# Splitting the finalize of the LayerNorm statistics of a hybrid decoder's mixer into parts between other work, and moving one PSUM eviction to VectorE

**Profiler page.** How to read it: one execution, slowest core, us unless ns; L and a number is a source line. 1 busy time by engine, 2 the same in 40 slices (tenths; PEclk the granted TensorE clock), 3 DMA queues, 4 the chain that set the end, 5 groups by cost and what they waited for, 6 DMA issues and landing times.

```text
span 3336.5 us, 45888 instructions; the slowest of 8 cores (3316.7 to 3336.5 us)
## 1 busy us (share of the span) xinstructions
PE 2884.2 (86%) x15608; PEld 1421.8 (43%) x15608; DVE 1438.0 (43%) x2743; ACT 1128.5 (34%) x2438; POOL 239.5 (7%) x341
## 2 busy tenths in 40 slices
PE   2898899998996989975998796999879968959996
PEld 2343343443442434433554353455435524525554
DVE  1423436633225366434223533775242243457724
ACT  1214315522134145313114522564031253146613
POOL 2000010110000101000000000010000000000000
PEclk9899898999998989986999897999979989979998
DMA  7112354543122535444102244244420122424341
GB/s 133 20 21 29 46 65 53 67 63 51 21 29 34 70 45 65 64 86 112 22 14 29 28 57 62 39 53 53 73 49 13 21 29 39 57 48 59 52 58 67
DMA packets 267696, 166.44 MB, mean 50 GB/s; under 512 B 6107, under 2 KB 260059, under 8 KB 267372
## 3 DMA queue, kind: packets, MB, share of 16 engines
q0 software_dynamic: 258176, 130.04, 30.5%
q1 hardware_dynamic: 9292, 33.48, 3.7%
HBM read 280.61 MB, written 16.71 MB: 89 GB/s over the span
## 4 chain that ended last, share of the span: by engine, by line
PE 76%; DVE 10%; ACT 5%; DMA 5%; issue 4%; SPq 1%; ACTq 0%; DVEq 0%; POOLq 0%
PE bank L195 74%; DVE h L411 2%; DVE ft L409 2%; ACT lz L579 1%; PE bank L211 1%; DMA stage<-conv_dw 1%; SPq L233 1%; DVE lnA L560 1%; DMA stage<-x_prompt 1%; DVE ft L575 1%; DVE ft L573 1%; DVE x L1026 1%; DMA y_prompt<-stage 1%; DMA stage<-state_ffn 1%; DMA stage<-state_conv 1%
## 5 line engine op out<-in xcount | busy, mean ns | idle before, releaser
L195 PE MATMUL bank<-h,wslot 128*128 128x512 bf16 (+1 forms) x6720 | 1371.8, 358 | 58.0 <-DVE h L411 44.8
L195 PEld LDWEIGHTS bank<-h,wslot 128*128 128x128 bf16 x6720 | 624.6, 100 | 737.8 <-issue 139.7
L195 PE MATMUL bank<-aext,d 128*128 128x512 bf16 (+2 forms) x2976 | 483.5, 320 | 8.2 <-DVE aext L507 8.2
L794 DVE SCALAR_TENSOR_TENSOR acc<-vext,fw,acc 128x512 f32<-128x512 bf16 (+2 forms) x528 | 315.8, 598 | 203.5 <-ACT acc L781 167.6
L195 PEld LDWEIGHTS bank<-aext,d 128*128 128x128 bf16 x2976 | 239.5, 97 | 247.6 <-issue 13.2
L195 PE MATMUL bank<-act,wslot 128*128 128x512 bf16 (+1 forms) x1760 | 326.5, 348 | 1.4 <-DVE histf L433 1.4
L492 DVE TENSOR_TENSOR d<-identb,cw 128x3968 bf16<-128x3968 bf16 x32 | 137.3, 4291 | 373.7 <-PE bank L195 373.7
L195 PEld LDWEIGHTS bank<-act,wslot 128*128 128x128 bf16 x1760 | 159.5, 98 | 168.4 <-issue 2.7
L211 PE MATMUL bank<-ident,stage 128*128 128x128 f32 (+7 forms) x456 | 74.7, 328 | 161.2 <-DMA stage<-state_ffn 49.1
L521 ACT ACTIVATE cs<-bank,vecs 128x512 bf16<-128x512 f32 (+1 forms) x80 | 50.1, 626 | 436.8 <-PE bank L195 436.8
L778 ACT ACTIVATE vext<-bank 128x512 bf16<-128x512 f32 (+2 forms) x264 | 125.7, 476 | 196.0 <-PE bank L195 188.2
(11 more groups left out here) (115 smaller groups left out, 2311.5 us busy)
## 6 DMA issues: line engine op xcount, KB each, us to landing
wslot<-w_up POOLq DMA_DIRECT2D x88, 512.0 KB, 7.4
wslot<-w_in POOLq DMA_DIRECT2D x80, 512.0 KB, 6.7
wslot<-w_down POOLq DMA_DIRECT2D x32, 512.0 KB, 7.4
wslot<-w_conv_out POOLq DMA_DIRECT2D x16, 512.0 KB, 6.0
wslot<-w_out POOLq DMA_DIRECT2D x16, 512.0 KB, 7.3
y_prompt<-stage SPq DMA_DIRECT2D x15, 512.0 KB
stage<-x_prompt SPq DMA_DIRECT2D x14, 512.0 KB
wslot<-w_down POOLq DMA_DIRECT2D x16, 384.0 KB, 8.3
```

Source lines behind the costliest of these rows:

```text
L195: ins = self.nc.tensor.matmul(m["out"], lhsT=m["lhsT"], rhs=m["rhs"], start=m["start"], stop=m["stop"])
L794: self.emit(self.DVE, lambda: nc.vector.scalar_tensor_tensor(out=pview(aV, seg), in0=ve.rhs(seg, 2 - k), scalar=self.fw[l][:, f, k:k + 1], ...
```

**Timings so far.**

| what | value |
|---|---|
| time before, median of 2 runs (lowest, highest) | 3475.95 us (3336.34, 3615.55) |
| time of the profiled execution | 3338.25 us |
| its span, slowest core (fastest core) | 3336.5 us (3316.7 us) |
| busy of the span: PE, DVE, ACT, POOL | 2884.2, 1438.0, 1128.5, 239.5 us |
| mean granted TensorE clock, all cores | 0.924 to 0.926 of full speed |
| chain that ended last, by engine | PE 76%, DVE 10%, ACT 5%, DMA 5%, issue 4% |

**Reference program.**

```python
z = rmsnorm(x, norm1_g) @ w_in                      # D -> 5D: za, zg, zp, gate_a, gate_b
a = za * jax.nn.sigmoid(zg)
a, new_conv = causal_dwconv(a, prev_conv, conv_dw)  # width 31
a = layernorm(a + conv_b, ln_g, ln_b)               # mean, variance over the 1024 channels
a = jax.nn.silu(a) @ w_conv_out
p, new_pool = multiscale_pool(zp, prev_pool, pos0)  # windows 2/4/8/16 minus the token itself
p = jnp.einsum("btgc,gcd->btgd", p.reshape(b, t, 4, 256), w_pool).reshape(b, t, 1024) * pool_scale
m = jax.nn.sigmoid(gate_a) * a + jax.nn.sigmoid(gate_b) * p
x = x + m @ w_out
```

**Change tried.** The finalize unit of a tile becomes four parts. Part 1 reads the two statistics banks by three ScalarE operations (the square of the mean, and copies of the mean and of the mean square) into SBUF. Part 2 is the subtraction on VectorE, part 3 the square root on ScalarE, part 4 the reciprocal and the product on VectorE, all from SBUF. Part 1 stands where the old unit stood; parts 2 to 4 of a tile are put between the next tile's statistics units (one after every third unit), and those of the last tile between the first apply units (one after every second). Besides, the pooling result is copied from PSUM to `pbuf` by VectorE instead of ScalarE.

```diff
-            def u_ab(t):
+            def ab_parts(t):
                 n = t.n
                 A, AB_ = lnA[t.idx], lnAB[t.idx]
                 Bm, BmB = lnB[t.idx], lnBB[t.idx]
-                self.emit(self.ACT, lambda: nc.scalar.activation(out=f[0][:, 0:n], in_=bM[:, 0:n], func=AF.Square), reads=[bMB], writes=[fB[0]])
-                self.emit(self.DVE, lambda: nc.vector.tensor_tensor(out=f[1][:, 0:n], in0=bQ[:, 0:n], in1=f[0][:, 0:n], op=ALU.subtract),
-                          reads=[bQB, fB[0]], writes=[fB[1]])
-                self.emit(self.ACT, lambda: nc.scalar.activation(out=f[0][:, 0:n], in_=f[1][:, 0:n], func=AF.Sqrt, bias=self.epsc[:, 0:1]),
-                          reads=[fB[1], self.constB], writes=[fB[0]])
-                self.emit(self.DVE, lambda: nc.vector.reciprocal(out=A[:, 0:n], in_=f[0][:, 0:n]), reads=[fB[0]], writes=[AB_])
-                self.emit(self.DVE, lambda: nc.vector.scalar_tensor_tensor(out=Bm[:, 0:n], in0=bM[:, 0:n], scalar=-1.0, in1=A[:, 0:n],
-                                                                           op0=ALU.mult, op1=ALU.mult), reads=[bMB, AB_], writes=[BmB])
+
+                def p1():
+                    self.emit(self.ACT, lambda: nc.scalar.activation(out=A[:, 0:n], in_=bM[:, 0:n], func=AF.Square), reads=[bMB], writes=[AB_])
+                    self.emit(self.ACT, lambda: nc.scalar.activation(out=Bm[:, 0:n], in_=bM[:, 0:n], func=AF.Copy), reads=[bMB], writes=[BmB])
+                    self.emit(self.ACT, lambda: nc.scalar.activation(out=f[0][:, 0:n], in_=bQ[:, 0:n], func=AF.Copy), reads=[bQB], writes=[fB[0]])
+
+                def p2():
+                    self.emit(self.DVE, lambda: nc.vector.tensor_tensor(out=f[0][:, 0:n], in0=f[0][:, 0:n], in1=A[:, 0:n], op=ALU.subtract),
+                              reads=[fB[0], AB_], writes=[fB[0]])
+
+                def p3():
+                    self.emit(self.ACT, lambda: nc.scalar.activation(out=f[0][:, 0:n], in_=f[0][:, 0:n], func=AF.Sqrt, bias=self.epsc[:, 0:1]),
+                              reads=[fB[0], self.constB], writes=[fB[0]])
+
+                def p4():
+                    self.emit(self.DVE, lambda: nc.vector.reciprocal(out=A[:, 0:n], in_=f[0][:, 0:n]), reads=[fB[0]], writes=[AB_])
+                    self.emit(self.DVE, lambda: nc.vector.scalar_tensor_tensor(out=Bm[:, 0:n], in0=Bm[:, 0:n], scalar=-1.0, in1=A[:, 0:n],
+                                                                               op0=ALU.mult, op1=ALU.mult), reads=[BmB, AB_], writes=[BmB])
+                return p1, [p2, p3, p4]
...
+            def weave(units, parts, step=3):
+                out = []
+                parts = list(parts)
+                for i, u_ in enumerate(units):
+                    out.append(u_)
+                    if parts and (i % step == step - 1):
+                        out.append(parts.pop(0))
+                return out + parts
+
             kk = 0
+            carry = []
             for t in G.tiles:
...
-                self.deferq.extend(lagged(F1, F2, 2))
-                self.deferq.append(lambda t=t: u_ab(t))
+                self.deferq.extend(weave(lagged(F1, F2, 2), carry))
+                p1, carry = ab_parts(t)
+                self.deferq.append(p1)
...
-            self.deferq.extend(lagged(F1, F2, 2))
+            ap_units = lagged(F1, F2, 2)
+            if len(G.tiles) == 1:
+                self.deferq.extend(carry + ap_units)
+            else:
+                self.deferq.extend(weave(ap_units, carry, step=2))
...
-                        self.emit(self.ACT, lambda: nc.scalar.activation(out=pbuf[:, cc, t.lo:t.lo + t.n], in_=bk[:, 0:t.n], func=AF.Copy),
+                        self.emit(self.DVE, lambda: nc.vector.tensor_copy(out=pbuf[:, cc, t.lo:t.lo + t.n], in_=bk[:, 0:t.n]),
                                   reads=[bB], writes=[pbufB[cc][t.idx]])
```

**Predicted.** PE was taken to bound the kernel, with only its pooling-stage waits, 100.6 us, able to give time back. 24 + 16 - 5 + 5 = 40 us off 3338 us gives 3298 us, range 3258 to 3334 us.

**After the run.** New time over old: 0.9813, so faster.

The kernel after takes 3275.53 us (median of 11 runs) against 3338.68 us for the kernel before (10 runs). The ratio is 0.9813, 95% interval 0.9802 to 0.9825: 1.87%, about 62 us, faster, which by the 2% bound still counts as the same. The 3475.95 us given for before was the median of two runs, one of them disturbed; the ratios here leave such runs out.

The account below looks back on a forecast made before the run.

Parts of the forecast that it names:

- The early release of the statistics banks: Pooling stage: three ScalarE reads free the statistics banks after 1.8 us, saving about 24 of 26.7 us of PE waits.
- The last tile's finalize: Waits for the pooling result: 5 us gained in each of group 0's two mixers, about 3 in group 1's; 16 us.
- The moved eviction: Pooling eviction, 0.6 us of ScalarE for 0.69 us of VectorE: a cost of 5 us while apply units drain.
- The strongest way to end slower: Evictions and reciprocal queue on VectorE, freed waits return, 80 evictions add 55 us: 3369 us; slower by over 2% 0.03.
- Fewer slow matmuls after stalls: PE in the pooling stage: shorter stalls spare a few slow matmuls after each, about 5 us gained.

**Why the prediction was right, and where its sum was not.**

The prediction said 3298 us, 40 us off, range 3258 to 3334 us; measured were 3275.53 us, 62 us off by the ratio. The direction and the range held, the range in part by luck: 24 us were booked on the early release, which alone gave 5 us or nothing that can be told, while about 33 us came from interleaving the earlier tiles, for which the sum had no term. The term for the release was wrong in its mechanism, the one for the last tile too small. The gains below are times of whole kernels and hold their share of the faster matmuls; they are not to be added to that term.

- **Main cause, measured.** Putting the parts of the finalize between other work made the gain. With the split alone, the eviction left on ScalarE, the kernel is 56 us faster. With the parts in place, one after the other where the old unit stood, it is within a fifth of a per cent of before (ratios 0.999 with the eviction on VectorE, 0.9984 with it on ScalarE). With only the last tile's parts in one block it is 37 us faster, with only the last tile's parts interleaved 22 us. Interleaving holds two things that no run separates: the new order, and that each part takes a place among the two queue units that a pooling step draws, so that the units behind it come later.

- **The early release of the statistics banks, taken at about 24 of the 26.7 us of waits for them.** This step failed, although the wait named did vanish. Released early but with the parts in place, the kernel gained 5 us (ratio 0.9984, interval 0.9972 to 0.9996) or, with the eviction on VectorE, nothing that can be told: the next tile's squares stood on ScalarE behind a square root that waited for VectorE, 15.5 to 15.7 us of new waits, and the reciprocal of 3.35 us held up what stood behind it on VectorE. In the kernel that gained 5 us the waits for the pooling result rose besides, from 73.9 to 78.0 us: 26.7 - 15.7 - 4.1 leaves 6.9 us. (Each tile also has two more ScalarE copies of about 0.6 us than before; the 5 us are net of them.) The prediction saw a wait end and took its length as the gain; it did not ask what stands next in each queue. By the code, release was a precondition, since the next tile's sums overwrite the banks before the later parts run. Interleaving the earlier tiles' parts, which the release allows, gave about 33 us more than the kernel with all parts in place: with the last tile's parts left in one block, the waits for the squares were 1.3 us instead of 15.5, those for the pooling result 53.5 us instead of 69.7.

- **The last tile's finalize, taken at 16 us, since its reciprocal stays on the same engines in the first apply rounds.** The mechanism was right, the size too small: 26 us, by putting the last tile's parts in one block again; 18 us, by interleaving them alone. In group 0, layer 0, the wait of 14.30 us fell to 0.86 us, and part of it did return: 3.36 us a few rounds later, for the gate's product held behind the apply work. But right after that wait PE ran 32 projection matmuls, 8.94 us, without a further one, and the reciprocal lies within them (321.45 us, the matmuls from 321.08 us): less returned than was charged.

- **The moved eviction, taken as a cost of 5 us.** No cost can be told. VectorE was said to be the busier engine while apply units drain; in group 0, layer 0, before, the two were even from the first apply operation to the end of the mixer's stretch (316.7 to 407.1 us): 42.1 us busy against 41.6 us of ScalarE. Alone it changes nothing that can be told (0.9987, 0.9934 to 1.004); with the split, 0.9813 against 0.9833 without it, with overlapping intervals: a gain of some 7 us or none. The strongest way to end slower, that all 80 evictions land on the path (3369 us), would have shown in both runs and shows in neither.

- **Fewer slow matmuls after stalls, taken at 5 us.** Right in kind, about 9 us with the split alone. Take in each of the four mixers the stretch from the first matmul that sums statistics to the first of `w_conv_out`, 587.4 us in all before and 526.7 us after. Before, PE is busy for 445.6 us of them and idle for 141.8 us. With the split alone the stretches take 533.5 us: the same 2261 matmuls take 436.7 us, and PE is idle for 533.5 - 436.7 = 96.8 us. So that kernel's 53.9 us are 45.0 us of waits and 8.9 us of matmuls that ran faster, at a granted clock of 0.91 to 0.93 instead of 0.87 to 0.89. (These are the slowest cores; over all eight, in the same stretches, PE is busy for 443.6 to 447.7 us before and 434.9 to 442.7 us then. The trace after lacks 39 matmul records there, so its own 431.7 us are not used for this.)

- **Table loads.** Interleaving a square root among sigmoids might have been paid in table loads. The traces show 10 loads ahead of the square roots both times, and 10 ahead of the sigmoids of gate and apply (6 + 4 before, 2 + 8 after), at 1283 ns each. The Trainium skill, ScalarE: Activation LUTs, section "What ACT_TABLE_LOAD costs", gives the same 1283 ns for the load itself; the trace agrees. The Trainium skill adds there a drain of about 1380 ns to each switch, and that does not show here: in the kernel after, where the first tile's statistics of group 1, layer 0 end, the squares end at 1765.94 us, the load starts at 1765.97 us and the square root at 1767.26 us. The number of loads is not what decided the time either: with the last tile's parts in one block they are 12 (6 ahead of the square roots, 2 + 4 ahead of the sigmoids) instead of 20, and that kernel is 26 us slower than the full change.

The sum over the four stretches of the kernel with the split alone, length and busy time of each engine in us:

```profile
sum 533.50, PE 436.74 PEld 201.55 DVE 245.11 ACT 298.25 POOL 35.51; mean PE 109.19 PEld 50.39 DVE 61.28 ACT 74.56 POOL 8.88
```

**What to carry to other kernels.**

On engines that run in the order of emission, a chain that passes back and forth between two engines can cost more than its own length when it is emitted as one block (here 8 us of finalize stood in a wait of 14.30 us): whatever stands behind each link waits too. Emit each link where its input is already there, with ready work between, and check it by asking at every link which instruction stands next in that queue; freeing the banks earlier, without moving the links, gained 5 us here, and moving the links as well 56 us. A wait that ends is not a gain until the next wait behind it is known.

**What the runs showed of the hardware.**

A long wait of PE was paid twice here. After the 14.30 us wait of the kernel before the granted clock was 0.52, half of full speed (1.2 of 2.4 GHz), for the next 4.9 us, and 1.00 after that. The 12 matmuls of those 4.9 us took 0.40 us each, the 45 after them 0.21 us: about 2.3 us on top of the wait. The stretches are the wait, the 4.9 us after it and the 9.6 us after those, in the kernel before:

```profile
core 7: us, PE busy (x) PEld busy (x) DVE busy (x) ACT busy (x) POOL busy (x), PEclk, DMA share, GB/s
311.20:325.50 14.30, 0.06 (x1) 0.00 (x0) 9.48 (x16) 7.93 (x12) 0.00 (x0) 0.69 0.11 15
325.50:330.40 4.90, 4.85 (x12) 1.74 (x13) 3.70 (x6) 3.45 (x6) 0.00 (x0) 0.52 0.00 0
330.40:340.00 9.60, 9.60 (x45) 4.20 (x43) 5.43 (x9) 4.55 (x8) 1.60 (x2) 1.00 0.27 30
```

Over the four stretches of the mixers the granted clock rose from 0.87-0.89 before to 0.91-0.94 after, with nothing changed in the matmuls. The prediction had this in kind, not in its size: with the split alone, 8.9 of the 53.9 us gained there, a sixth.
